# Differential attention: one short head and one long head in turn, in place of all short heads first

### What does this kernel compute?

```python
def diff_attention(q, k, v, lam_params, g_norm, lambda_init):
    ...
    def block(inp):
        qblk, t0 = inp
        tq = t0.astype(jnp.float32) + jnp.arange(Q_BLOCK, dtype=jnp.float32)
        bias = -slopes[:, None, None] * jnp.abs(tq[:, None] - pos[None, :])
        s = jnp.einsum('ibhqd,ibhkd->ibhqk', qblk, kh) + bias
        p = jax.nn.softmax(s, axis=-1)
        a = p[0] - lam * p[1]
        return jnp.einsum('bhqk,bhkv->bhqv', a, vh)
    o = lax.map(block, (qb, starts))
    o = o.transpose(1, 2, 0, 3, 4).reshape(B, H, T, DIFF_DV)
    o = rmsnorm(o, g_norm) * (1.0 - lambda_init)
    ...
```

### What does the change do?

The order of the list of heads.

The two loops of the list comprehension change places. The list was four short heads and then four long heads; now it is short 0, long 0, short 1, long 1, and so on. The turns, their sizes, the lag of five turns, the rings and the buffers are computed from the list by the same code as before.

```diff
-        heads = [(sum(SEQS[:g]), T, h) for g, T in enumerate(SEQS) for h in range(H)]
+        heads = [(sum(SEQS[:g]), T, h) for h in range(H) for g, T in enumerate(SEQS)]
```

### Where does the old version spend its time?

One profiled execution on the slowest core, in us unless ns is written; L12 is line 12 of the kernel. 1 busy time (PEld: TensorE's weight loads), 2 busy tenths in 40 slices (PEclk: granted clock), 3 DMA queues, 4 the chain that ended last, 5 costly groups with the idle time before them and its releaser, 6 DMA issues. The chain is left out here.

```text
span 3535.9 us, 46863 instructions
## 1 busy us (share of the span) xinstructions
PE 3370.4 (95%) x16944; PEld 2625.5 (74%) x16944; DVE 2065.7 (58%) x4688; ACT 1329.2 (38%) x2165; POOL 1216.5 (34%) x511
## 2 busy tenths in 40 slices
PE   7999999999999999999999887999999978999998
PEld 5888888877888888888877764666666545888887
DVE  3322312226655665565557778989988745666554
ACT  2111111123333333333333225666666645333332
POOL 2322412333333333333333224776677622100000
PEclk9999999999999999999999998999999989999999
DMA  6545545463453544544348865121221075775662
GB/s 204 177 156 176 178 152 178 163 233 121 136 180 118 179 135 124 169 140 132 114 159 272 296 201 164 57 79 39 72 61 54 23 258 196 247 238 195 202 213 84
DMA packets 318419, 554.64 MB, mean 157 GB/s; under 512 B 35437, under 2 KB 115565, under 8 KB 318190
## 3 DMA queue, kind: packets, MB, share of 16 engines
q1 hardware_dynamic: 266510, 470.74, 40.9%
q10 hardware_dynamic: 51680, 80.91, 6.3%
HBM read 382.03 MB, written 169.50 MB: 156 GB/s over the span
## 5 line engine op out<-in xcount | busy, mean ns | idle before, releaser
L665 POOL TENSOR_TENSOR glaf_w_lo<-early_raw,glaf_w_hi 128x1024 fp32r<-128x1024 f32 x140 | 345.1, 2465 | 711.3 <-ACT glaf_w_hi L639 711.3
L694 PE MATMUL glaf_dense_acc<-h_hi,glaf_w_hi 128*128 128x512 f32 x1120 | 452.0, 404 | 4.1 <-ACT glaf_dense_out L648 4.1
L694 PE MATMUL glaf_dense_acc<-h_lo,glaf_w_hi 128*128 128x512 f32 x1120 | 438.6, 392 | 0.0
L694 PE MATMUL glaf_dense_acc<-h_hi,glaf_w_lo 128*128 128x512 f32 x1120 | 437.0, 391 | 0.0
L1671 DVE CUSTOM_DVE_ANT_0 diff_p<-diff_s_ps,diff_table 128x512 f32<-128x512 f32 x544 | 345.4, 685 | 41.1 <-PE diff_s_ps L1536 39.0
L451 POOL TENSOR_TENSOR proj_w_lo<-early_raw,proj_w_hi 128x1024 fp32r<-128x1024 f32 x84 | 204.4, 2436 | 479.4 <-DVE proj_w_hi L414 479.4
L1497 POOL TENSOR_SCALAR diff_p<-diff_p,diff_ratio 128x1024 f32<-128x1024 f32 (+1 forms) x80 | 270.1, 3376 | 176.6 <-DVE diff_ratio L1691 176.6
L1615 ACT ACTIVATE diff_p<-diff_p,diff_neg_max 128x2048 f32<-128x2048 f32 (+1 forms) x160 | 278.6, 1742 | 41.8 <-DVE diff_neg_max L1681 41.7
L1535 PE MATMUL diff_s_ps<-diff_k,diff_q_high 128*128 128x512 f32 x544 | 246.3, 453 | 40.3 <-DVE diff_mx L1671 23.8
L1560 PE MATMUL diff_oT_ps<-diff_aT,diff_v 128*128 128x512 f32 x544 | 273.7, 604 | 6.0 <-ACT diff_aT L1609 6.0
L1062 DVE COPY_PREDICATED glaf_att<-glaf_picked,glaf_att_ps 128x256 f32<-128x256 int32 x280 | 147.2, 526 | 214.6 <-PE glaf_att_ps L827 207.7
(11 more groups left out here) (215 smaller groups left out, 7369.8 us busy)
## 6 DMA issues: line engine op xcount, KB each, us to landing
early_raw<-in_w_zg SPq DMA_DIRECT2D x180, 512.0 KB, 4.2
early_raw<-in_w_stream SPq DMA_DIRECT2D x80, 512.0 KB, 3.5
scratch_zg<-glaf_dense_out SPq DMA_DIRECT2D x140, 256.0 KB, 2.2
items_raw<-in_w_br SPq DMA_DIRECT2D x120, 256.0 KB, 3.0
merge_gate<-scratch_zg SPq DMA_DIRECT2D x120, 256.0 KB, 3.3
scratch_featT<-proj_out ACTq DMA_DIRECT2D x80, 256.0 KB, 2.2
items_br_hi<-scratch_item_hi SPq DMA_DIRECT2D x60, 256.0 KB, 6.5
items_br_lo<-scratch_item_lo SPq DMA_DIRECT2D x60, 256.0 KB, 7.1
```

The source lines that it names most:

```text
L665: pool.tensor_tensor(self.w_lo[:, s], self.raw[:, u % self.RAW], self.w_hi[:, s], ALU.subtract).then_inc(self.lo_split, 1)
L694: done = pe.matmul(self.acc[:, u % self.BANKS], a, x, start=i == 0, stop=i == self.PER - 1)
```

### How fast was the old version?

| what | value |
|---|---|
| median of 3 runs | 3539.0 us |
| the runs | 3538.6 to 3540.56 us |
| the profiled execution's own time | 3538.0 us |
| its span in the profile | 3535.9 us |
| mean granted clock of TensorE | 0.982 |
| TensorE matmuls busy | 3370.4 us (95%) |
| VectorE busy | 2065.7 us (58%) |
| ScalarE busy | 1329.2 us (38%) |
| GpSimd busy | 1216.5 us (34%) |
| score matmuls of the differential stage | from 2124.7 to 2802.5 us of the span |

### Faster or slower?

Slower: a run takes 1.1% more time than it did.

The kernel after took 3576.77 us (median of 4 runs, 3575.18 to 3579.68), the kernel before beside it 3539.78 us: 37.0 us more, a ratio of 1.0106 with a 95% interval of 1.0088 to 1.0123. The change makes the kernel slower by 1.1%.

A forecast was written before the change was run, and what follows sets the result against it. The prediction took TensorE and VectorE to bound long-long turns, VectorE long-on-short, TensorE short-on-long. Its turn terms summed to +31 us, plus 2 us for loads, giving 3571 us, range 3553 to 3590 us.

The forecast's parts named there:

- Twelve long-long turns go, -118 us: Differential stage: 12 turns pairing a new long head with an old long one disappear, at 9.82 us each, -118 us.
- Eleven long-on-short turns come at 9.45 us, +104 us: Differential stage: 11 turns of new long on old short appear, paced by VectorE at 9.45 us each, +104 us.
- Eleven short-short turns go, -45 us: Differential stage: 11 turns pairing new short with old short disappear, at 4.1 us each, -45 us.
- Twelve short-on-long turns come at 7.0 us, +84 us: Differential stage: 12 turns of new short on old long, absent from the earlier trace, appear at 7.0 us each, +84 us.
- One turn with nothing old, +6 us: Stage start: one long turn with nothing old replaces a short turn with nothing old, +6 us.
- +2 us for loads needed sooner: Stage start: ALiBi table and fourth key chunk, needed 12 turns sooner by the first long head, estimated at 2 us.
- The way to a faster kernel that was named: Light turns clear VectorE's backlog: long-on-short 8.0 us, short-on-long 6.0 us, no start wait; about 3535 us, faster 0.07.

### Why was the prediction right, and which of its terms missed?

The forecast was 3571 us, 3553 to 3590 us, slower with a chance of 0.85. Measured: 3576.77 us against 3539.78 us, 37.0 us slower where 31 us plus 2 us had been summed up.

**Main cause, shown.** In each turn TensorE computes the scores of a new block and the transposes and values of one five turns older. Long on long, TensorE and VectorE are both nearly full (98% and 90% busy in 39.28 us for four turns). The alternation breaks this balance: short on old long is held by TensorE (27.27 of 28.87 us busy, VectorE 19.79), long on old short by VectorE (31.32 of 32.87 us), and neither can lend its idle time to the other. With the combinations, exponentials and bias work of VectorE, ScalarE and GpSimd cut by half, TensorE's work left whole, the new and the old order took the same time (3502.73 and 3503.56 us); with full work they lie 37.0 us apart. About 9 us of that are the start's, which that pair hides because it also clears buffers there. Which of the three engines counts was not tested apart; VectorE is named for its busy time. With only one short head moved behind a long one, late in the stage, the kernel took 7.0 us more (ratio 1.0021, 1.0012 to 1.0031). Three such exchanges are 21 us by that median, and 27 us by the turns of the kernel after. The clock isn't the cause: at the third exchange of the kernel after, TensorE ran at full clock but for a few microseconds, and the four short turns and the eight long ones behind them still took 103.0 us, where the kernel before has 94.7 us for four short turns behind short ones and eight steady long ones.

**The second cause, shown: the start.** With the same single exchange but the first long head at turn 4, the kernel took 16.6 us more, 9.6 us beyond the exchange itself. The trace after has the waits: 4.95 us of VectorE on the ALiBi table, 4.12 us of TensorE on the fourth key chunk. Its load was issued at 2140.71 us of the span, behind the table and the values, 5.3 us after the first short head had left the chunk's place in the ring.

Point by point, the steps of the sum against the turns of the two traces:

- *Twelve long-long turns go, -118 us.* Measured -110.4 us. The steady turn was right (9.82 us). But the first long-on-long turn behind a run of long on short takes 12.9 to 16.0 us at the three exchanges, in place of 10.9 us, for VectorE is behind with its combination there (TensorE waits 2.0 us for it).
- *Eleven long-on-short turns come at 9.45 us, +104 us.* Measured +89.1 us: such a turn takes 8.02 us. This term was mis-sized. The 9.45 us came from the starts of GpSimd's rows, which follow VectorE; four of them spanned three long-on-short turns and the dear long-on-long turn behind. Measured at TensorE's first score the run is cheaper and what follows is dearer. Together these two terms, long-long and long-on-short, were -14 us in the forecast and -21.3 us in the traces.
- *Eleven short-short turns go, -45 us.* Measured -46.1 us.
- *Twelve short-on-long turns come at 7.0 us, +84 us.* Measured 7.23 us and +86.7 us. This kind stood in no trace; taking the scores' share off a long-long turn was enough to price it, and the trace has TensorE busy for 94% of it. VectorE, said to be half idle there, was busy for 69% of it; and TensorE, said to have little work in long-on-short turns, was busy for 82% of them. So each turn has less room than the forecast gave it.
- *One turn with nothing old, +6 us, and +2 us for loads needed sooner.* Measured +16.4 us for the two kinds of turn without old work. The 2 us for the loads are the step that failed: the two waits came to 9 us together. Between 2110 and 2160 us of the span 10.33 MB move, at a mean of 207 GB/s, and the fourth key chunk stands behind 1.5 MB of table and 1 MB of values in them. The kernel before moves 10.06 MB in the same stretch; its first long turn came 12 turns later and had no wait for a load.

The misses of +8 us (start) and -7 us (long-long and long-on-short together) nearly cancel by luck, so the total came closer than its parts. The way to a faster kernel that was named, light turns working off VectorE's backlog, did not come to pass: long on short did take the 8.0 us that it named, but it took 7.85 us in the kernel before too, so that was no gain. Short on long ran at 7.2 us, not 6.0, the start waited, and the long turn behind got dearer.

**A forecast of mine that fell.** With bias work and exponentials halved I expected the gap between the orders to shrink to 5 to 15 us; it stayed at 33.5 us. Long-on-short turns did fall to 6.7 us, and the exchange of the turns themselves to +0.5 us, but VectorE and GpSimd still filled most of those turns (86% and 74%), the next long turn took 13.2 to 16.5 us (in the first case at a mean granted clock of 0.79), and the start kept its wait. Only with the combinations lighter too did both go, the wait at the start because that run also clears buffers there.

### What carries over to other kernels?

In a software pipeline like this one, with a fixed order of instructions and few buffers between the engines, what a stage costs is near the larger of two engines' work in each turn, summed, and not the larger of their totals: keep heavy beside heavy when the two halves of a heavy turn fill different engines evenly. Price a new pairing by taking one half's work off a turn that the trace has, and take the turns' lengths from an operation near the start of every turn (here TensorE's first score), not from an engine that follows. Before moving a large item forward, count the bytes queued ahead of what it needs.

### What did the runs show of the hardware?

**The clock fell at some of the light turns and not at others.** At two of the three exchanges of the kernel after, TensorE's granted clock halved, from 2.4 to 1.2 GHz, in the long turn behind the long-on-short ones. Before that it had waited 2.0 us for VectorE, after a run of turns in which weight loads filled 52% of the time. The windows view of TensorE alone there (length, busy us, granted clock, DMA share, GB/s):

```profile
2551.00:2554.00 3.00, 3.00 (x17) 0.65 0.71 199
2554.00:2557.00 3.00, 3.00 (x10) 0.50 0.00 0
2557.00:2560.00 3.00, 3.00 (x12) 0.71 0.00 0
```

The turn took 16.0 us where the third place, at full clock, took 12.9 us. That place came behind the same kinds of turn and the same wait (1.97 us), so these runs don't show what decides. The clock also fell for a few us within the long-on-short turns at all three places, as it did in the kernel before (0.60 in 2209 to 2212 us). The Trainium skill ("TensorE: Matmul & The Clock Gate", What's actually happening) names these two levels as the states of the clock gate, and the trace agrees: 0.50 at the bottom, and values between only in stretches that hold a change. It cost less than it looks, for the group of four turns took 41.8 us against 40.3 us at full clock, and at the other place with a fall 40.2 us: the turns that followed were shorter (9.75 and 8.9 us against 10.3 and 9.9 us).

**A small operation of VectorE ends when GpSimd's addition ends.** VectorE's timeline of the kernel before, an operation on four values per partition:

```profile
2307.32 2.33 DVE L133 TENSOR_SCALAR diff_stat<-diff_stat 128x4 int32<-128x4 int32 x1
```

And GpSimd's timeline, its addition at the same time:

```profile
2307.23 2.40 POOL L1501 TENSOR_TENSOR diff_a<-diff_p 128x1024 f32<-128x1024 f32 x1
```

They end within 0.02 us of each other (2309.65 and 2309.63), and the same pair meets so at 14 places of the kernel before. In the kernel after the mean of that small operation is 1.57 us. In the new order with the bias work and exponentials halved it is 0.17 us, but the wait only moved: a neighbour of the same kind (128x4, line 135) rose from 0.16 to 0.52 us in the mean of 60. With GpSimd's combinations halved too both are at 0.17 us or less. VectorE's 128x512 gating product went from 2.15 us by 1.13 us to 0.79 us in these three kernels. Not every operation is held: the bias operations, which read one input from PSUM, keep their 0.68 us while GpSimd's scaling runs (VectorE at 2304.29, GpSimd from 2303.15 to 2307.08). So a part of VectorE's busy time is GpSimd's work, but a small one in the long-on-short turns: in the four turns from 2331.77 us one gating product of 2.63 us stands out, some 1.8 us of 31.32. The Trainium skill ("SBUF — State Buffer", Who interferes with whom) says that the two share a port pair as an exclusive lock, and, for VectorE's modes that use both ports, that whoever issues first has it for the whole instruction while the other is fully blocked. The rows agree as to the wait: VectorE's operation starts 0.09 us behind GpSimd's and ends with it. In which mode it ran no row shows.
